# Two-layer encoder step: the sample tile goes first between the layers, and two weight blocks are issued before a wait

**Profiler page.** One profiled execution on the slowest core, in us unless ns is written; L12 is line 12 of the kernel. 1 busy time (PEld: TensorE's weight loads), 2 busy tenths in 40 slices (PEclk: granted clock), 3 DMA queues, 4 the chain that ended last, 5 costly groups with the idle time before them and its releaser, 6 DMA issues.

```text
span 1111.2 us, 17650 instructions
## 1 busy us (share of the span) xinstructions
PE 1034.2 (93%) x6738; PEld 731.8 (66%) x6738; DVE 419.5 (38%) x1363; ACT 228.2 (21%) x714; POOL 250.9 (23%) x417
## 2 busy tenths in 40 slices
PE   7999999998999998879999999999998999997984
PEld 6777777885555555558768677687887555554542
DVE  1234454433333332233343443435465333432225
ACT  4334443011000000013132323323221000000002
POOL 3613332001222221124121221212211122221212
PEclk9999999999999998999999999999999999998998
DMA  9413040768999999986320312209068999999996
GB/s 311 121 55 114 1 190 25 284 224 323 420 419 417 418 418 420 418 300 205 125 78 21 113 61 96 65 13 390 1 247 279 406 418 419 417 416 419 419 411 257
DMA packets 73335, 282.15 MB, mean 254 GB/s; under 512 B 10410, under 2 KB 37114, under 8 KB 47200
## 3 DMA queue, kind: packets, MB, share of 16 engines
q1 hardware_dynamic: 58768, 249.31, 57.0%
q0 software_dynamic: 14480, 31.65, 8.2%
HBM read 268.66 MB, written 28.70 MB: 268 GB/s over the span
## 4 chain that ended last, share of the span: by engine, by line
PE 79%; DMA 11%; DVE 4%; issue 2%; ACT 2%; SPq 2%; POOL 0%; DVEq 0%; POOLq 0%; ACTq 0%
PE ps L1869 23%; PE ps L2173 16%; PE ps L1861 11%; PE ps L2185 8%; DMA area<-in_w_up 8%; PE ps L2158 2%; PE ps L2404 2%; PE ps L1841 2%; PE ps L2180 2%; DMA area<-y_scratch 2%; SPq L539 2%; PE ps L1932 1%; PE ps L2054 1%; PE ps L2069 1%; PE ps L2370 1%
## 5 line engine op out<-in xcount | busy, mean ns | idle before, releaser
L1869 PE MATMUL ps<-area 128*128 128x256 f32 x1152 | 265.7, 384 | 8.1 <-DVE area L1692 3.0
L2173 PE MATMUL ps<-area 128*64 128x256 f32 x976 | 227.6, 387 | 15.7 <-DMA area<-in_w_up 11.7
L1869 PEld LDWEIGHTS ps<-area 128*128 128x128 f32 x1152 | 213.9, 191 | 40.3 <-issue 5.2
L2174 PE MATMUL ps<-area 128*64 128x256 f32 x944 | 220.5, 388 | 0.0
L2173 PEld LDWEIGHTS ps<-area 128*64 128x64 f32 x976 | 130.9, 139 | 81.3 <-issue 16.2
L715 POOL DMA_INDIRECT y_scratch<-area,idx_i x64 | 63.8, 997 | 331.9 <-DVE area L1545 286.1
L1861 PE MATMUL ps<-area 128*128 128x272 f32 x512 | 123.6, 395 | 3.9 <-DVE area L1704 3.9
L2174 PEld LDWEIGHTS ps<-area 128*64 128x64 f32 x944 | 126.7, 139 | 0.0
L2185 PE MATMUL ps<-area 128*64 128x512 f32 x236 | 114.2, 607 | 5.7 <-issue 4.9
L2186 PE MATMUL ps<-area 128*64 128x512 f32 x236 | 114.2, 607 | 0.0
L1530 DVE SCALAR_TENSOR_TENSOR area<-ps,area 64x256 f32<-64x256 f32 x64 | 31.4, 491 | 218.6 <-ACT area L1021 218.6
(11 more groups left out here) (252 smaller groups left out, 1203.0 us busy)
## 6 DMA issues: line engine op xcount, KB each, us to landing
area<-in_w_gate SPq DMA_DIRECT2D x61, 1024.0 KB, 24.1
area<-in_w_up SPq DMA_DIRECT2D x59, 1024.0 KB, 21.4
area<-in_w_down SPq DMA_DIRECT2D x59, 1024.0 KB, 27.7
area<-in_w_b_qkv SPq DMA_DIRECT2D x12, 1024.0 KB, 8.6
area<-y_scratch SPq DMA_DIRECT2D x8, 1024.0 KB, 10.7
area<-in_w_a_qkv SPq DMA_DIRECT2D x6, 1024.0 KB, 13.1
hid<-in_w_down SPq DMA_DIRECT2D x6, 1024.0 KB, 21.8
hid<-in_w_up SPq DMA_DIRECT2D x6, 1024.0 KB, 28.0
```

The source lines that it names most:

```text
L1869: ins = nc.tensor.matmul(ps[:r, bank, at_col:at_col + F], x[:, k, COL[t]:COL[t] + r], w[:, k, :], start=k == k0, stop=k == k1 - 1)
L2173: nc.tensor.matmul(ps[0:CAP, bank, 0:F], x[:, k, :], wg[:, k, :], start=k == 0, stop=k == KD - 1)
L2174: ins = nc.tensor.matmul(ps[CAP:P, bank, 0:F], x[:, k, :], wu[:, k, :], start=k == 0, stop=k == KD - 1)
```

**Old kernel.**

- median of 3 runs: 1115.81 us
- the profiled execution: its own time, its span: 1112.98 us, 1111.2 us
- TensorE matmuls (PE): 1034.2 us busy, 93% of the span
- TensorE weight loads (PEld): 731.8 us, 66%
- VectorE (DVE), ScalarE (ACT), GpSimd (POOL): 419.5, 228.2, 250.9 us
- TensorE's granted clock 470 to 481, 481 to 486.4, 486.4 to 547 us: 1.00, 0.68, 1.00
- DMA share 476 to 481, 481 to 486.4, 486.4 to 490 us: 0.29, 0.80, 1.08

**Computes.**

```python
for i in range(DEPTH):                       # DEPTH = 2
    hp_n, hs_n = rms_norm(hp, norm_mix[i]), rms_norm(hs, norm_mix[i])
    # layer 0: sliding-window attention; layer 1: differential attention
    #   layer 1: qkv = h @ w_qkv; softmax over map 1 minus lam * softmax over map 2
    hp = hp + yp
    hs = hs + ys
    hp = hp + hier_moe(rms_norm(hp, norm_ffn[i]), ...)
    hs = hs + hier_moe(rms_norm(hs, norm_ffn[i]), ...)
y_prompt, y_sample = rms_norm(hp, norm_final), rms_norm(hs, norm_final)
```

**Change tried.** The third tile order becomes 4, 0, 1, 2, 3. SyncE issues the K and V weight blocks of the first pair ahead of its wait for the scatters and not between the tiles. Of the first pair's products the sample rows' (`KS`) come first; their turned K follows the K product of tile 0, and the others move accordingly. The orders of ScalarE, VectorE and GpSimd and the counts that they wait for are changed to match, and three idle products stand ahead of the first turn where five did.

```diff
-TILES = [[0, 1, 2, 3, 4], LATE, [0, 1, 2, 3, 4], LATE, [4, 0, 1, 2, 3]]
+TILES = [[0, 1, 2, 3, 4], LATE, [4, 0, 1, 2, 3], LATE, [4, 0, 1, 2, 3]]
...
-    order = [x for kv in zip(k, v) for x in kv] + rest + q if p == 0 else k + rest + q + v
+    if p == 0:
+        k = [("K", 0, 4)] + k[1:]
+        v = v[:3] + [("V", 3, 3)]
+        q = [("Q", arg, None) for _, arg, _ in q]
+    order = [("KS", None, None)] + [x for kv in zip(k, v) for x in kv] + rest[1:] + q if p == 0 else k + rest + q + v
...
+            if layer == 0:
+                for key, _ in B_LOADS[:2]:
+                    load_after_owner(key)
             for b in range(2):
                 sp.wait_ge(scat[b], NE // 2 * (layer + 1) * 16)
...
-                if layer == 0 and i < 2:
-                    load_after_owner(B_LOADS[i][0])
...
         xt_copy(2, 0)
         square(2, 0)
         square(2, 1)
+        xt_copy(2, 1)
+        sample_first_half(0)
+        square(2, 2)
         pos_act_copy(pos_no(0, "K", 0))
-        xt_copy(2, 1)
-        square(2, 2)
-        pos_act_copy(pos_no(0, "K", 1))
         xt_copy(2, 2)
         square(2, 3)
-        pos_act_copy(pos_no(0, "K", 2))
+        pos_act_copy(pos_no(0, "K", 1))
         xt_copy(2, 3)
         square(2, 4)
+        pos_act_copy(pos_no(0, "K", 2))
+        xt_copy(2, 4)
         pos_act_copy(pos_no(0, "K", 3))
-        xt_copy(2, 4)
...
+        combine(0, 4)
+        xt_copy(2, 0)
         combine(0, 0)
-        xt_copy(2, 0)
+        xt_copy(2, 1)
+        pos_dve_copy(pos_no(0, "KS"))
         combine(0, 1)
-        xt_copy(2, 1)
+        xt_copy(2, 2)
         combine(0, 2)
         pos_dve_copy(pos_no(0, "V", 0))
         combine(0, 3)
-        xt_copy(2, 2)
-        combine(0, 4)
+        xt_copy(2, 3)
         pos_dve_copy(pos_no(0, "V", 1))
-        xt_copy(2, 3)
+        xt_copy(2, 4)
         pos_dve_copy(pos_no(0, "V", 2))
-        xt_copy(2, 4)
         pos_dve_copy(pos_no(0, "V", 3))
-        pos_dve_copy(pos_no(0, "KS"))
...
         idle_products(8)
-        pe.wait_ge(tile_in[0], 48)
-        idle_products(5)
+        pe.wait_ge(tile_in[4], 32)
+        idle_products(3)
         flips(2, 0)
-        for t in range(NT):
-            copied(2, t)
-            if t < 4:
-                position(pos_no(0, "K", t))
-                flips(2, t + 1)
-                position(pos_no(0, "V", t))
+        copied(2, 0)
         position(pos_no(0, "KS"))
+        flips(2, 1)
+        for t in range(4):
+            copied(2, t + 1)
+            position(pos_no(0, "K", t))
+            if t < 3:
+                flips(2, t + 2)
+            position(pos_no(0, "V", t))
         position(pos_no(0, "F"))
```

More of the change, by code:

```diff
@@ L782, in table @@
             ins.then_inc(prepared, 1)
-        for i in range(NT):
-            r = ROWS[i]
+        for i, t in enumerate(TILES[2]):
+            r = ROWS[t]
             norm_small(2, i)
             pool.wait_ge(rstd_ready, 2 * NT + i + 1)
-            nc.gpsimd.tensor_scalar(root_of[:r, COL[i]:COL[i] + r], ident[:r, :r], rstd[:r, i:i + 1], 1.0, ALU.mult, ALU.mult) \
+            nc.gpsimd.tensor_scalar(root_of[:r, COL[t]:COL[t] + r], ident[:r, :r], rstd[:r, t:t + 1], 1.0, ALU.mult, ALU.mult) \
                 .then_inc(y_ready, 1)
@@ L1059, in pos_act_copy @@
             if x.main in ("K", "V") and x.pair == 0:
-                act.wait_ge(rstd_ready, 2 * NT + x.arg + 1)
+                act.wait_ge(rstd_ready, 2 * NT + x.arg + 2)
             if x.main == "K":
@@ L1078, in sample_first_half @@
             if p == 0:
-                act.wait_ge(rstd_ready, 3 * NT)
+                act.wait_ge(rstd_ready, 2 * NT + 1)
             nc.scalar.activation(kbt[pb][0:DEC, 4, :], ps[0:DEC, bank, 0:F], ACT.Copy, scale=rstd[:DEC, 4:5])
@@ L1086, in _ @@
         square(2, 1)
+        xt_copy(2, 1)
+        sample_first_half(0)
+        square(2, 2)
         pos_act_copy(pos_no(0, "K", 0))
-        xt_copy(2, 1)
-        square(2, 2)
-        pos_act_copy(pos_no(0, "K", 1))
         xt_copy(2, 2)
         square(2, 3)
-        pos_act_copy(pos_no(0, "K", 2))
+        pos_act_copy(pos_no(0, "K", 1))
         xt_copy(2, 3)
         square(2, 4)
+        pos_act_copy(pos_no(0, "K", 2))
+        xt_copy(2, 4)
         pos_act_copy(pos_no(0, "K", 3))
-        xt_copy(2, 4)
[L1098 to L1102, removed]
+        pos_act_copy(pos_no(0, "F"))
         act.wait_ge(layer1_in, 48)
@@ L1689, in pos_dve_copy @@
             if x.main in ("K", "V") and x.pair == 0:
-                dve.wait_ge(rstd_ready, 2 * NT + x.arg + 1)
+                dve.wait_ge(rstd_ready, 2 * NT + x.arg + 2)
             if x.main == "K":
@@ L1695, in pos_dve_copy @@
                 if x.pair == 0:
-                    dve.wait_ge(rstd_ready, 3 * NT)
+                    dve.wait_ge(rstd_ready, 2 * NT + 1)
                 nc.vector.scalar_tensor_tensor(krow, ps[DEC:2 * DEC, x.bank, 0:F], rstd[:DEC, 4:5], krow,
@@ L1729, in _ @@
         dve.sem_inc(roots, 1)
-        for n in range(pos_no(0, "KS") + 1, PER_PAIR):
-            if POS[n].dve:
-                pos_dve_copy(n)
+        for n in range(pos_no(0, "Q", (0, 0)), PER_PAIR):
+            pos_dve_copy(n)
         dve.wait_ge(layer1_in, 48)
```

**Outcome.** The edit hardly moved the run time (+0.32%).

The changed kernel takes 1118.03 us (median of 20 runs) against 1115.37 us for the kernel before (20 runs). That is 2.66 us more, and 0.03 us above the forecast range. The ratio is 1.0032, with a 95% interval of 1.0023 to 1.0042; it compares fast runs alone, without one slow run of the changed kernel (1170.38 us, granted clock 0.896), and isn't the quotient of the two medians, which is 1.0024.

A forecast was written before the change was run, and what follows sets the result against it. The prediction took a serial hand-over, then TensorE, to bound the kernel where the change acts. A 1.7 us later start plus 0.8 us waiting on VectorE, less 2.85 us moved, gave 0.35 us gain: 1115.3 us, range 1112.3 to 1118.0.

The forecast's parts named there:

- the forecast range: Whole kernel: 1112.3 to 1118.0 us around a forecast of 1115.3 us, with chance 0.73 of staying within 0.3%.
- The step that failed: Last scatters of the first expert layer: the two early weight blocks may delay them by some tenths, not counted.
- the sum: Last scatter to last Q product: 1.7 + 0.8 - 2.85, a gain of 0.35 us.
- a small gain: Whole change: 0.35 us gained, forecast as no change that matters; faster by over 0.3% had chance 0.13.
- The hand-over: Last scatter through tile 0's readback, addition and turn: K of tile 0 starts at 494.1, 1.7 us late.
- The work moved in front: TensorE before K of tile 0: sample tile's turn, 0.99 us, and K and V products, 1.86 us, leave the stretch.
- a wait of 0.8 us for VectorE: Before tile 1: VectorE also adds the sample rows' second half, holding TensorE about 0.8 us once.
- The clock: TensorE between 488 and 494: small products with gaps keep K and V at lower clock, about 4 us; slower overall 0.14.
- early blocks help tile 0 land sooner: Readback of tile 0: 2 MB out of its way makes it land earlier, but VectorE wouldn't use it.

**Why the prediction was wrong.**

The changed kernel is slower by 0.32% (0.23 to 0.42%), 1118.03 us against 1115.37. The main cause of the loss: the two weight blocks, issued ahead of SyncE's wait for the scatters, fill the DMA engines just when the last expert output is scattered to HBM, and everything between the layers waits for that scatter. It took 5.91 us instead of 2.48. With the blocks moved early in the old kernel and nothing else changed the scatter took 6.05 us and the kernel was slower by 0.33% (0.16 to 0.50%), as much as with the whole change. With 1.75 MB of other reads taken out of the queue ahead of them, and the blocks as early as in the change, it took 2.83 us, and the stretch from the scatter's issue to the last Q copy, in one trace each, fell from 68.37 to 64.85 us.

- **The step that failed.** The prediction said that the blocks "may hold up the last scatters by some tenths". It stood outside the sum, at nothing. That term measured 3.43 us and turned a small gain into a loss. I had seen that the DMA engines were half idle before 481 us (share 0.29 from 476 on) and took this for free room. What I didn't ask is who used the room. The last six scatters of the first expert layer, in the kernel before, show it: their median is 6.6 us to landing, mostly while weights stream, and the last one, with the queue nearly drained, took 2.5 us. The Trainium skill, DMA: Bandwidth & Descriptors, section "Queues, rings and completion order", says that each DMA engine takes turns between the queue rows that have work for it, one packet at a time. By that rule a scatter on GpSimd's queue shares every engine with SyncE's backlog and needn't wait for all of it. The traces agree: the scatter took 2.39 us with no block early, 3.92 with one and 5.91 with two, while the two blocks themselves took 23.3 and 24.6 us from issue to landing, and the second landed behind the scatter.
- **The hand-over was sized right.** K of tile 0 was to start 1.7 us later because the sample tile goes first; seen from the readback's issue, with those reads out of the way it started 1.58 us later (13.02 us against 11.44), in the changed kernel 2.03 us later. The 0.45 us between them are in the idle products: 7.12 us instead of 6.67. TensorE had stood idle for 7.64 us and not 4.56, and the granted clock from 481 to 486.4 us was 0.50 and not 0.68.
- **The work moved in front paid a little more than forecast.** 2.05 us were forecast: the sample tile's turn and products, less a wait of 0.8 us for VectorE. Measured, the part from K of tile 0 to the last Q copy is 2.70 us shorter (48.93 us against 51.63); the wait on VectorE was 0.42 us.
- **The sum with its terms as measured.** 3.43 for the scatter, 2.03 for the hand-over, -2.70 for the products and -0.03 for the gap before the readback's issue give 2.73 us; the medians lie 2.66 us apart. With 1.75 MB of reads taken out, the changed kernel's stretch of 64.85 us is 0.79 us under the old kernel's 65.64, and 0.94 us under that of the old order with the same early blocks and the same reads taken out (65.79). With the full queue it is 0.54 us over that of the old order with the same early blocks (68.37 against 67.83), where tile 0 landed sooner. Each is one trace, so what the order is worth by itself is only roughly known.
- **The clock was the wrong fear here.** The strongest way to a slower kernel was said to be K and V products at the lower clock level, 4 us. In the changed kernel the granted clock was 1.00 from 490 us on, and K of tile 0 took 3.72 us in both kernels. With both blocks in their old place the sample products did run at the lower level: 3.64 us instead of 1.93, at a granted clock of 0.52, behind a wait of 5.60 us for a weight block.
- **A gain that is not established.** I said that early blocks help tile 0 land sooner. Before, it took 6.36 us. In the old order with both blocks early it took 4.9 us with the full queue, but 6.29 us with 1.75 MB of reads taken out; why is open. In the changed kernel it landed 6.9 us after its issue, by about 490.6 us, and VectorE began to add it at 491.72 us, right behind its copy of the sample tile, so this did not decide anything.
- **The two halves of the change belong together.** With the new order and the blocks in their old place the kernel took 1121.29 us (ratio 1.0061): the sample products read both blocks, and the V block, issued among the readbacks, landed 11.48 us after its issue.

**What to carry to other kernels.**

A quiet stretch of the DMA engines isn't free room if a small transfer runs in it on which the chain of waits hangs: look up how long such transfers take when the queue is full (here 6.6 us, median) and when it has nearly drained (2.5 us) before prefetching into it. Price a prefetch by the bytes that are still queued when that transfer is issued, and not by when the prefetch is issued. And when work that reads weights is moved to the front, check that all of its weights have landed by then: a 1 MB block issued among other reads of up to 1 MB took 9.0 to 11.5 us to land.

**What the runs showed of the hardware that I had not expected.**

One scatter of some 0.13 MB in rows of 2 KB (the last two together moved 0.26 MB) took 2.4 to 2.8 us from issue to landing where other traffic had ended or was about to, 3.92 us with one 1 MB block queued early and 5.91 to 6.05 us with two. So a small DMA on GpSimd's queue is delayed by the backlog of SyncE's.

TensorE's rests here cost more than the rest itself. The sample products took 3.64 us after 5.60 us of idling (granted clock 0.52 from 490 to 494 us) and 1.93 us after 0.91 us (1.00). The eleven idle products took 6.67 us behind 4.56 us of idling and 7.12 us behind 7.64 us.
